# Keeping a 16-bit copy of every weight slab in device memory during the first of three passes

## The chip, the cores and the metric

The kernel runs on eight cores of one Trainium2 chip. Each core computes one of the eight prompt requests and sixteen of the 128 sample requests; no data passes between cores, and every core reads all the weights. The metric is the device time of the slowest core in microseconds (us). A core has the engines PE (TensorE), DVE (VectorE), ACT (ScalarE), POOL (GpSimd) and SP (SyncE), and 16 DMA engines, which work through the queues that SP and POOL fill.

## The reference

One decoder layer, applied to 2048 prompt tokens and 128 sample tokens per core, model width 1024:

```python
x = x + FFN_RES * rmsnorm(swiglu(rmsnorm(x, g1), ff1_w_gate, ff1_w_up, ff1_w_down), g1_post)
mix, ... = token_mixer(rmsnorm(x, g_mix_pre), conv4_buf, lru_h0, conv31_buf, p)   # w_in, two causal convolutions, RG-LRU scan, LayerNorm, w_out
x = x + rmsnorm(mix, g_mix_post)
x = x + rmsnorm(memory_attention(rmsnorm(x, g_mem_pre), mem_k, mem_v, w_q, w_o), g_mem_post)
x = x + FFN_RES * rmsnorm(swiglu(rmsnorm(x, g2), ff2_w_gate, ff2_w_up, ff2_w_down), g2_post)
```

Weights come as 32-bit floats; the FFN's inner width is 2816.

## The kernel before

The tokens are worked off in three passes, and in each pass in two half-streams, a and b. A pass covers 384 tokens of a and 256, 256 and 384 of b; b also carries the 128 sample tokens, in the first pass through the FFN, mixer and attention's queries, in the second from attention's output to the end. Each half goes through four stages: f0 (first FFN: 22 units `gu`, then 8 `dn`), mx (mixer: eight channel steps `fr`/`bk`, a LayerNorm, 8 `out`), at (attention) and f1 (second FFN). Stream m computes the memory keys and values during the first f0; stream s is the sample requests' attention, which lies inside the first pass's f1. The order in which each engine takes the streams is written out by hand (`TURNS`).

Weights don't stay on the core. They pass through `ring`, 12 buffers of 128 x 2048 in 16 bits (512 KB each). One buffer load is a slab. `slab_order` is the order in which PE first uses the slabs; PE waits on `slab_in[n % 12]` before the first matmul with slab n, and halves a and b both read it before it is free. A pass needs 122 slabs: 33 in f0 (`wgu`, `wd`), 48 in the mixer (`win`, `taps`, `wout`; the third of each three `taps` slabs is half as wide), 8 in attention (`wq`, `wo`) and 33 in f1. The first pass also has 8 for stream m (`wk`, `wv`) and 32 for stream s (`kTs`, `vs`), 406 in all. The slabs from 0 to 161 belong to the first pass.

`gpsimd_program` issues all slab loads, in slab order, on POOL's queue (q0): for slab n it waits until slab n - 12 is free (`slab_free`, signalled by PE) and issues one DMA that reads 1 MB of 32-bit floats and writes 512 KB of 16-bit floats; the cast is made by the DMA (L1419). In between it issues loads of sample state (`sample_state`).

`sync_program` issues the other DMAs on SP's queue (q1): the tokens `x_in`, the outputs, and in each mixer step a round trip per half through device memory, in which the result of the long convolution, `Cp`, is written to `cnv_dram` (L1452), waited for (L1454) and read back in another order (L1459). SP takes these strictly in turn. The writes alternate between two buffers `Cp`, and DVE waits for the write of step c - 2 before it fills one again. The LayerNorm after the eighth step (`ln`) waits for the last read, into `TX`, and the `out` units wait for it. Other lines that come up: L552 is the matmul of most groups, L646 and L658 are the mixer's convolutions with `taps`, L713 is the output projection of the mixer.

Of the kernel before, what the change touches and what calls it, by code (L numbers as in the profile page):

```python
# [7 lines left out]
BF16 = mybir.dt.bfloat16  # L8
# [6 lines left out]
NFC = 22  # L15
# [8 lines left out]
J = W // 4  # L24
NRING = 12
NROT = 6
LAG = 19.0
TRIP = 4.0
PAIR = 0.0
# [53 lines left out]
TAGS = ("f0", "mx", "at", "f1")  # L83
# [122 lines left out]
def memory_units():  # L206
    out = [(("m", 0, "kv", "ps", 0), 8 * mm_us(NMEM), [], 80.0, [])]
    for o in range(8):
        out.append((("m", 0, "kv", "k", o), 8 * mm_us(NMEM), [(0, "kv", "wk", o // 2)], 3.5 if o == 0 else 1.0, []))
    for half in range(2):  # L210
        for mc in range(2):
            out.append((("m", 0, "kv", "v", 2 * half + mc), 8 * mm_us(512), [(0, "kv", "wv", half, q) for q in range(2)], 8.0 if half + mc == 0 else 1.0, []))
    return out


def sample_units():
    out = []
    for q in range(NREQ):
        out.append((("s", 0, "at", "ss", q), 0.5, [(0, "at", "ks", q)], 18.0, [(("b", S_IN, "at", "q", 7), 10.0)]))
        out.append((("s", 0, "at", "os", q), 0.7, [(0, "at", "vs", q)], 1.0, []))  # L220
    return out


def last_use(units):
    last = {}
    for sid, us in units.items():
        for key, _, slabs, _, _ in us:
            for s in slabs:
                last[s] = key if sid != "a" else last.get(s, key)
    return last  # L230


def time_table():

    units = {"m": memory_units(), "s": sample_units(), "a": stream_units("a"), "b": stream_units("b")}
    nominal = [u[1] for u in units["a"]]
    last = last_use(units)
    pos = {s: 0 for s in units}
    before = {s: 0.0 for s in units}
    ahead = {"a": 0.0, "b": 0.0}  # L240
    at, number, avail, free = {}, {}, [], {}
    t = 0.0
    while any(pos[s] < len(units[s]) for s in units):
        ready = {}
        for s in units:
            if pos[s] == len(units[s]):
                continue
            key, us, slabs, gap, after = units[s][pos[s]]
            if any(k not in at for k, _ in after):
                continue  # L250
            when = max([before[s] + gap] + [at[k][1] + g for k, g in after])
            n = len(number)
            ok = True
            for sl in slabs:
                if sl in number:
                    when = max(when, avail[number[sl]])
                else:
                    if n - NRING >= 0 and n - NRING not in free:
                        ok = False
                        break  # L260
                    when = max(when, free.get(n - NRING, 0.0) + 5.0, (avail[-1] if avail else 8.0) + 3.3 * (n - len(number) + 1))
                    n += 1
            if ok:
                ready[s] = when
        assert ready, (pos, t)
        now = [s for s in ready if ready[s] <= t]
        if not now:
            t = min(ready.values())
            continue
        if "m" in now or "s" in now:  # L270
            s = "m" if "m" in now else "s"
        elif len(now) == 2:
            s = "a" if ahead["a"] - ahead["b"] < LAG else "b"
        else:
            s = now[0]
        key, us, slabs, gap, after = units[s][pos[s]]
        for sl in slabs:
            if sl not in number:
                n = number[sl] = len(number)
                avail.append(max(free.get(n - NRING, 0.0) + 5.0, (avail[-1] if avail else 8.0) + 3.3))  # L280
        at[key] = (t, t + us)
        t += us
        before[s] = t
        for sl in slabs:
            if last[sl] == key:
                free[number[sl]] = t
        if s in ahead:
            ahead[s] += nominal[pos[s]]
        pos[s] += 1
    return at, last  # L290
# [16 lines left out]
def build_program():  # L307
    nc = bass.Bass("TRN2", target_bir_lowering=False)  # L308
# [40 lines left out]
    for sid in "ab":  # L349
        for i in range(2):  # L350
            cnv_dram[sid, i] = nc.dram_tensor("cnv_%s%d" % (sid, i), [128 * W], F32, kind="Internal").ap()

    at, last = time_table()

    def start(*key):
# [33 lines left out]
    with ExitStack() as st:  # L389
        def sb(name, shape, dt):  # L390
            return nc.alloc_sbuf_tensor(name, list(shape), dt)
# [3 lines left out]
        def sem(name, step=1):  # L395
            every.append(Sig(st.enter_context(nc.semaphore(name)), step))
            return every[-1]
# [34 lines left out]
        ring = [sb("ring%d" % i, [128, 2048], BF16) for i in range(NRING)]  # L432
# [39 lines left out]
        act_norm, act_ffn, act_mix, act_att, act_mem, act_const = [sem("act_" + s) for s in ("norm", "ffn", "mix", "att", "mem", "const")]  # L472
        dve_norm, dve_ffn, dve_mix, dve_att, dve_mem, dve_const = [sem("dve_" + s) for s in ("norm", "ffn", "mix", "att", "mem", "const")]
        slab_in = [sem("slab_in%d" % i, 16) for i in range(NRING)]
        in_vecs, in_zs, in_h0, in_wlru, in_sel, in_mem = [sem("in_" + s, 16) for s in ("vecs", "zs", "h0", "wlru", "sel", "mem")]
        in_gs = [sem("in_gs%d" % i, 16) for i in range(2)]
        in_x = {(sid, q): sem("in_x_%s%d" % (sid, q), 16) for sid in "ab" for q in range(4)}
# [7 lines left out]
        slab_order = []  # L485
# [33 lines left out]
        def tensor_program(pe):  # L519
            del slab_order[:]  # L520
            number = {}
            turn = {"n": 0}
            gone = [None] * NROT

# [14 lines left out]
            def bank(name, sig, *event):  # L539

                b = turn["n"] % NROT
                turn["n"] += 1
# [844 lines left out]
        def gpsimd_program(pool):  # L1387
            def source(si, tag, kind, *i):
                if kind == "gu":
                    return wgu_d[tag][i[0]]  # L1390
                if kind == "wd":
                    return wd_d[tag][i[0]]
                if kind in ("zb", "za"):
                    return win_d[i[0]][:, 2048:4096] if kind == "zb" else win_d[i[0]][:, 0:2048]
                if kind == "tp":
                    return taps_d[i[0]][:, 2048 * i[1]:min(2048 * i[1] + 2048, 5120)]
                if kind == "wv":
                    return wv_d[i[0]][:, 2048 * i[1]:2048 * i[1] + 2048]
                return {"out": wout_d, "wq": wq_d, "wo": wo_d, "wk": wk_d, "ks": kTs_d, "vs": vs_d}[kind][i[0]]

            gs = {"n": 0}

            def sample_state():
                c = gs["n"]
                gs["n"] = c + 1
                if c >= 2:
                    pool.wait_ge(*dve_mix("gsx", c - 2))
                pool.dma_start(out=gsb[c % 2][:].rearrange("p g r t -> p (g r t)"), in_=gs_d[c]).then_inc(*in_gs[c % 2].up(c))

            for n, key in enumerate(slab_order):  # L1410
                src = source(*key)
                if n < 2:
                    pool.wait_ge(*in_x["a", (1, 3)[n]](0))
                if n == 2 * NRING:
                    pool.dma_start(out=sel[:].rearrange("p g x -> p (g x)"), in_=sel_d).then_inc(*in_sel.up("sel"))
                    pool.dma_start(out=wlru[:].rearrange("p h s j -> p (h s j)"), in_=wlru_d).then_inc(*in_wlru.up("wlru"))
                if n >= NRING:
                    pool.wait_ge(*slab_free[n - NRING])
                pool.dma_start(out=ring[n % NRING][:, :src.shape[1]], in_=src).then_inc(slab_in[n % NRING].sem, 16)  # L1419
                if key[0] == S_IN and key[2] == "tp" and key[4] == 0:  # L1420
                    sample_state()


        def sync_program(sp):
# [78 lines left out]
            sp.wait_ge(out_end.sem, 6 * 16)  # L1503

        programs = (tensor_program, scalar_program, vector_program, gpsimd_program, sync_program)
        for program in programs:
            program(Count())
        for s in every:
            s.count, s.counted = 0, True
        with nc.Block() as block:  # L1510
            block.tensor(tensor_program)
            block.scalar(scalar_program)
            block.vector(vector_program)
            block.gpsimd(gpsimd_program)
            block.sync(sync_program)
# [132 lines left out]
```

## Time and profile before

| | us |
|---|---|
| runs | 2145.91 and 2291.12, median 2218.52 |
| profiled execution, device time | 2148.98 |
| its span (slowest core, core 2) | 2147.4 |
| spans of the eight cores | 2121.0 to 2147.4 |
| PE busy | 1856.0 (86%) |
| ACT busy | 1001.4 (47%) |
| DVE busy | 888.7 (41%) |
| POOL's queue, share of the 16 DMA engines | 59.5% |
| mean granted TensorE clock | 0.925 |

All times below are from the start of core 2's span. Read along it, the first pass is f0 to about 255, mixer to 470 with its last steps to 406, attention to 575, f1 to about 768; the second pass's mixer runs its steps from 944 to 1078 and ends about 1140; the third's from 1643 to 1772 and about 1828. The share of the DMA engines is the time that packets took over the time of 16 engines; where packets overlap on an engine it can pass 1. GB/s counts the bytes written at the destination, so a casting load counts with half of what it reads.

### The profile page before, as it was taken

Reading aid. Unit: us, or ns where it says so; the run is one execution under the profiler, and the core shown is the slowest. Engines: PE = TensorE matmul, PEld = TensorE weight load, DVE = VectorE, ACT = ScalarE, POOL = GpSimd, SP = SyncE. Lnnn points to the kernel's source line nnn. Section 1 sums busy time; section 2 is a strip of 40 time slices with the busy share of each in tenths; the row PEclk is TensorE's granted clock in tenths of the full one; section 3 lists DMA queues with packets and bytes.
Section 4 is the critical chain, followed back from the end, with each engine's and each line's share of the span. In section 5 each row is a group of like instructions: output and inputs, shape, how many; then the busy total and the mean of one; then the engine's idle time right before and its main releaser. Section 6 shows DMA issues by size and latency. Waiting matters only on the chain.

```text
span 2147.4 us, 39953 instructions; the slowest of 8 cores (2121.0 to 2147.4 us)
## 1 busy us (share of the span) xinstructions
PE 1856.0 (86%) x13903; PEld 1173.8 (55%) x13904; DVE 888.7 (41%) x2014; ACT 1001.4 (47%) x1789; POOL 220.6 (10%) x420
## 2 busy tenths in 40 slices
PE   6989898749899989987737999999998884989996
PEld 3546466525567756765625556656664552545663
DVE  1220567755342052065645352142116676535213
ACT  2322468757532331257757651242134786765122
POOL 1110011100101120101110001000010110000000
PEclk9999899869999989998968899999998996999998
DMA  9699478835699999657883446576653787424641
GB/s 179 112 165 153 72 128 154 156 72 79 122 169 166 151 179 171 112 84 134 161 149 51 98 94 103 98 148 105 102 83 66 146 162 146 73 46 73 104 70 67
DMA packets 110032, 252.45 MB, mean 118 GB/s; under 512 B 33904, under 2 KB 57328, under 8 KB 109424
## 3 DMA queue, kind: packets, MB, share of 16 engines
q0 software_dynamic: 59904, 208.40, 59.5%
q1 hardware_dynamic: 49936, 41.50, 7.1%
q8 instruction: 119, 1.95, 0.4%
q14 instruction: 73, 0.60, 0.1%
HBM read 437.39 MB, written 22.29 MB: 214 GB/s over the span
## 4 chain that ended last, share of the span: by engine, by line
PE 68%; DMA 12%; DVE 8%; ACT 6%; issue 4%; DVEq 0%; POOL 0%; SPq 0%; ACTq 0%; POOLq 0%
PE ps L552 55%; PE ps L713 4%; DMA ring<-wgu 3%; DMA ring<-taps 2%; DMA cnv_a<-Cp_a 2%; PE ps L574 2%; DMA cnv_b<-Cp_b 2%; PE ps L658 2%; DVE x_b L1115 1%; ACT L846 1%; DMA TX_a<-cnv_a 1%; DVE yg_b L1113 1%; PE ps L567 1%; PE ps L635 1%; PE ps L646 1%
## 5 line engine op out<-in xcount | busy, mean ns | idle before, releaser
L552 PE MATMUL ps<-yg_a,ring 128*128 128x384 bf16 x2976 | 526.7, 334 | 17.2 <-DMA ring<-wgu 10.9
L552 PE MATMUL ps<-yg_b,ring 128*128 128x384 bf16 (+1 forms) x2976 | 456.5, 309 | 5.9 <-ACT TX_a L917 3.3
L552 PEld LDWEIGHTS ps<-yg_a,ring 128*128 128x128 bf16 x2976 | 296.3, 100 | 221.9 <-issue 44.6
L552 PEld LDWEIGHTS ps<-yg_b,ring 128*128 128x128 bf16 x2976 | 290.1, 98 | 151.2 <-issue 9.6
L846 ACT ACT_TABLE_LOAD x171 | 219.4, 1283 | 4.1 <-PEq L308 1.1
L552 PE MATMUL ps<-big_a,ring 128*128 128x384 bf16 x1248 | 216.0, 327 | 2.2 <-DMA ring<-wd 2.2
L552 PE MATMUL ps<-big_b,ring 128*128 128x384 bf16 (+2 forms) x1504 | 201.1, 285 | 2.3 <-DMA ring<-kTs 2.2
L1125 DVE TENSOR_TENSOR big_b<-Cp_b,ps 128x384 bf16<-128x384 f32 (+1 forms) x132 | 67.2, 509 | 299.6 <-PE ps L552 288.0
L898 ACT ACTIVATE Cp_a<-ps 128x384 f32<-128x384 f32 x132 | 64.7, 490 | 252.7 <-PE ps L552 236.6
L1125 DVE TENSOR_TENSOR big_a<-Cp_a,ps 128x384 bf16<-128x384 f32 x132 | 72.5, 553 | 250.1 <-PE ps L552 249.2
L898 ACT ACTIVATE Cp_b<-ps 128x384 f32<-128x384 f32 (+1 forms) x132 | 60.0, 454 | 229.0 <-PE ps L552 213.6
L552 PEld LDWEIGHTS ps<-big_a,ring 128*128 128x128 bf16 x1248 | 122.1, 98 | 80.8 <-issue 3.9
L552 PEld LDWEIGHTS ps<-big_b,ring 128*128 128x128 bf16 x1504 | 129.9, 98 | 63.9 <-issue 3.6
L1113 DVE TENSOR_TENSOR yg_a<-yg_a,rstd_a 128x384 f32<-128x384 f32 x96 | 53.1, 553 | 233.3 <-ACT rstd_a L851 233.3
L881 ACT ACTIVATE sd_a<-ps 128x384 bf16<-128x384 f32 x96 | 47.9, 499 | 203.7 <-PE ps L552 186.1
L1419 POOL DMA_DIRECT2D ring<-wgu x132 | 69.9, 538 | 610.8 <-PE ps L552 455.9
L713 PE MATMUL ps<-big_a,ring 128*128 128x384 bf16 x384 | 81.2, 361 | 34.4 <-ACT big_a L985 34.4
L881 ACT ACTIVATE sd_b<-ps 128x384 bf16<-128x384 f32 (+1 forms) x96 | 43.4, 452 | 101.6 <-PE ps L552 76.3
L713 PEld LDWEIGHTS ps<-big_a,ring 128*128 128x128 bf16 x384 | 40.2, 105 | 72.2 <-issue 52.5
L1419 POOL DMA_DIRECT2D ring<-taps x72 | 38.3, 535 | 353.4 <-PE ps L552 115.0
L1419 POOL DMA_DIRECT2D ring<-wd x66 | 34.9, 532 | 278.9 <-PE ps L552 268.5
L713 PE MATMUL ps<-big_b,ring 128*128 128x384 bf16 (+1 forms) x384 | 59.6, 308 | 0.2 <-ACT big_b L985 0.2
(250 smaller groups left out, 2276.0 us busy)
## 6 DMA issues: line engine op xcount, KB each, us to landing
ring<-wgu POOLq DMA_DIRECT2D x132, 512.0 KB, 10.7
ring<-wd POOLq DMA_DIRECT2D x66, 512.0 KB, 6.4
ring<-win POOLq DMA_DIRECT2D x48, 512.0 KB, 9.7
ring<-taps POOLq DMA_DIRECT2D x48, 512.0 KB, 9.0
ring<-wout POOLq DMA_DIRECT2D x24, 512.0 KB, 11.1
ring<-kTs POOLq DMA_DIRECT2D x16, 512.0 KB, 11.7
ring<-vs POOLq DMA_DIRECT2D x16, 512.0 KB, 11.1
ring<-taps POOLq DMA_DIRECT2D x24, 256.0 KB, 7.5
```

The costliest lines, as they stand in the source:

```text
L552: ins = pe.matmul(out, l, m, start=(k == 0), stop=(k == n - 1))
L567: pe.matmul(ps[g.stat][:, :n], ones[:, :], g.roll[:, d % 2, :n], start=(d == 0), stop=(d == 7)).then_inc(*pe_norm.up("ysum", si, tag, g.si ...
L574: ins = pe.matmul(out, w[:, k, :], g.hT[:, k, :n], start=(k == 0), stop=(k == 7))
L635: ins = pe.matmul(bv[:, f, :jn], sel[:, f, 96 - 32 * p:224 - 32 * p], g.Gp[c % 2][:, p, :jn], start=(p == 0), stop=(p == 3))
L658: ins = pe.matmul(bv[:, f, 0:m], w, g.Y[c % 2][:, f, o:o + m], start=(o == 0), stop=(o == NTAP - 1))
L713: ins = pe.matmul(b[:, :n], sv[:, k, :], g.big[:, k, :n], start=(k == 0), stop=(k == 15))
L846: act.preload_act_table_set(fits[0])
L881: act.activation(out=g.roll[:, d % 2, :n], in_=src, func=AF.Square).then_inc(*act_norm.up("ysq", si, tag, sid, d))
L898: act.activation(out=g.Cp[j % 2][:, :n], in_=ps[bank_of["gate", si, tag, sid, j]][:, :n], func=AF.Silu).then_inc(*act_ffn.up("silu", si, t ...
L1113: dve.tensor_tensor(out=g.yg[:, d, :n], in0=g.yg[:, d, :n], in1=g.rstd[:, :n], op=ALU.mult).then_inc(*dve_norm.up("ygr", si, tag, sid, d))
L1125: dve.tensor_tensor(out=g.big[:, j, :n], in0=g.Cp[j % 2][:, :n], in1=ps[bank_of["up", si, tag, sid, j]][:, :n], op=ALU.mult).then_inc(*dve ...
L1419: pool.dma_start(out=ring[n % NRING][:, :src.shape[1]], in_=src).then_inc(slab_in[n % NRING].sem, 16)
```

## The change

A buffer `cache` in device memory gets a place of 512 KB for each of the 122 weight slabs of a pass. In the first pass, after the load of slab n is issued, POOL handles slab n - 3: it waits until that slab has landed in the ring, and issues a DMA that writes the 16-bit slab to its place. The slabs of streams m and s are left out. Before the load of slab n + 12 into the same buffer, POOL also waits until this write has landed. In the second and third pass the load reads the 16-bit copy (512 KB, no cast) instead of the 32-bit weights, after a wait for the copy's write. Both kinds of DMA are issued on POOL's queue.

```diff
+KEEP = 3
...
+    cache = nc.dram_tensor("cache", [len(kept_at), 128, 2048], BF16, kind="Internal").ap()
...
+        slab_kept = [sem("slab_kept%d" % i, 16) for i in range(NRING)]
...
+            def keep(n):
+
+                key = slab_order[n]
+                if key[0] or key[1:] not in kept_at:
+                    return
+                w = min(2048, source(*key).shape[1])
+                pool.wait_ge(slab_in[n % NRING].sem, 16 * (n // NRING + 1))
+                pool.dma_start(out=cache[kept_at[key[1:]]][:, :w], in_=ring[n % NRING][:, :w]).then_inc(*slab_kept[n % NRING].up(n))
+                kept[n] = kept[key[1:]] = slab_kept[n % NRING].sem, slab_kept[n % NRING].count
+
             for n, key in enumerate(slab_order):
                 src = source(*key)
...
                 if n >= NRING:
                     pool.wait_ge(*slab_free[n - NRING])
+                    if n - NRING in kept:
+                        pool.wait_ge(*kept[n - NRING])
+                if key[0]:
+                    pool.wait_ge(*kept[key[1:]])
+                    src = cache[kept_at[key[1:]]][:, :src.shape[1]]
                 pool.dma_start(out=ring[n % NRING][:, :src.shape[1]], in_=src).then_inc(slab_in[n % NRING].sem, 16)
+                if n >= KEEP:
+                    keep(n - KEEP)
```

`key[0]` is the pass, 0 to 2. No other engine's program changes, nor does the order of slabs.

## Rows read from the trace of the kernel before

**Rows 1.** First line of the page: the span.
```profile
span 2147.4 us, 39953 instructions; the slowest of 8 cores (2121.0 to 2147.4 us)
...
```

**Rows 2.** Busy time by stage: PE, PEld, DVE, ACT, POOL (instructions), clock, DMA share, GB/s.
```profile
...
0.00:60.00 60.00, 39.57 (x202) 19.96 (x202) 11.98 (x32) 14.62 (x30) 6.67 (x16) 1.00 0.88 163
...
133.00:255.00 122.00, 105.58 (x611) 60.34 (x610) 26.07 (x50) 34.51 (x69) 15.85 (x30) 0.92 0.86 136
255.00:406.00 151.00, 136.01 (x1493) 93.75 (x1492) 104.55 (x292) 102.55 (x144) 20.20 (x38) 0.93 0.73 130
...
575.00:650.00 75.00, 67.22 (x570) 44.68 (x568) 33.66 (x76) 32.49 (x70) 14.25 (x27) 0.91 1.02 163
650.00:731.00 81.00, 79.55 (x700) 58.49 (x698) 13.61 (x31) 24.51 (x49) 11.95 (x23) 1.00 0.98 157
...
944.00:1078.00 134.00, 104.66 (x1207) 80.68 (x1206) 77.40 (x204) 95.83 (x142) 17.11 (x32) 0.92 0.73 130
...
1245.00:1626.00 381.00, 367.04 (x2191) 215.09 (x2189) 107.25 (x202) 115.49 (x223) 35.35 (x67) 0.97 0.60 102
1643.00:1772.00 129.00, 112.39 (x1171) 78.25 (x1169) 88.26 (x225) 98.27 (x138) 17.05 (x32) 0.97 0.74 141
...
```

**Rows 3.** Chain that ended last, its longest pieces: start, length, what.
```profile
...
16.89 36.92 DMA ring<-wgu
...
133.77 17.07 DMA ring<-wgu
...
723.35 8.16 DMA ring<-wd
...
1056.70 13.54 DMA cnv_b<-Cp_b
1070.81 3.42 DMA cnv_a<-Cp_a
1074.83 20.55 DMA cnv_b<-Cp_b
1095.99 20.98 DMA cnv_a<-Cp_a
1117.09 2.63 DMA TX_a<-cnv_a
...
1777.63 7.90 DMA cnv_a<-Cp_a
1785.65 16.33 DMA TX_a<-cnv_a
...
```

**Rows 4.** Slab loads (L1419) issued up to 18 us, and their landing.
```profile
...
L1419 POOL DMA_DIRECT2D ring<-wgu x12: 527/580/662, 7.8 to 17.4; - x12
...
DMA to landing us min/median/max: 10.2/23.3/38.9
```

**Rows 5.** Landing of the slab loads issued from 1250 to 1600.
```profile
...
DMA to landing us min/median/max: 5.0/6.0/11.9
```

**Rows 6.** DMA rate in 40 slices from 2100 us on.
```profile
...
GB/s 0 0 0 0 0 0 0 0 0 0 0 0 14 0 0 0 0 0 0 0 0 0 0 0 0 243 370 372 325 0 0 0 0 74 374 369 374 317 145 0
...
```

**Rows 7.** DMA issues from 270 to 406: kind, count, KB, median us to landing.
```profile
...
cnv_a<-Cp_a SPq DMA_DIRECT2D x7, 192.0 KB, 7.0
cnv_b<-Cp_b SPq DMA_DIRECT2D x5, 192.0 KB, 8.8
...
```

**Rows 8.** The same view from 944 to 1078.
```profile
...
cnv_a<-Cp_a SPq DMA_DIRECT2D x7, 192.0 KB, 3.5
...
cnv_b<-Cp_b SPq DMA_DIRECT2D x6, 128.0 KB, 15.8
...
```

**Rows 9.** The last two slab loads issued before 1100, and their landing.
```profile
...
L1419 POOL DMA_DIRECT2D ring<-wq x2: 537/542/547, 1099.1 to 1099.6; - x2
...
DMA to landing us min/median/max: 16.0/17.1/18.1
```

**Rows 10.** Who waited from 944 to 1078: us in total, times, longest.
```profile
...
PE ps L646 <- DMA ring<-taps: 19.6, 5, 6.2
...
```

More of the change, by code:

```diff
@@ L351, in build_program @@
             cnv_dram[sid, i] = nc.dram_tensor("cnv_%s%d" % (sid, i), [128 * W], F32, kind="Internal").ap()
+    kept_at = {}
+    for tag in TAGS:
+        for kind, count in {"mx": (("zb", 8), ("za", 8), ("tp", 24), ("out", 8)), "at": (("wq", 4), ("wo", 4))}.get(tag, (("gu", NFC), ("wd", 11))):
+            for i in range(count):
+                kept_at[(tag, kind) + ((i // 3, i % 3) if kind == "tp" else (i,))] = len(kept_at)
+    cache = nc.dram_tensor("cache", [len(kept_at), 128, 2048], BF16, kind="Internal").ap()
     at, last = time_table()
@@ L1408, in sample_state @@
                 pool.dma_start(out=gsb[c % 2][:].rearrange("p g r t -> p (g r t)"), in_=gs_d[c]).then_inc(*in_gs[c % 2].up(c))
+            kept = {}
+            def keep(n):
[6 more added lines that the diff above has]
+                kept[n] = kept[key[1:]] = slab_kept[n % NRING].sem, slab_kept[n % NRING].count
             for n, key in enumerate(slab_order):
```

## The prediction

> **What bounds the kernel now.** I read the busy time by stage first, then the chain that ended last, then the DMA views of the stretches where that chain names a DMA.
>
> By stage, PE is busy for nearly all of most stretches, with two kinds of hole: the ends of the mixers and the starved part of the first pass. The DMA engines are full only in the first pass: share 0.88 up to 60 us, and 1.02 and 0.98 from 575 to 731. From 1245 to 1626, in the second pass's f1 and the third's f0, it is 0.60 with PE at 367 of 381 us [rows 2]. So the first pass is short of DMA and the long FFN stretches of the later passes are not.
>
> The chain says where this sets the end. It runs through slab loads for 36.9 us at the start, for 17.1 us at 134 and for 8.2 us at 723 [rows 3]. It also names the round trips of the mixer's tail: 13.5, 3.4, 20.6 and 21.0 us from 1056.7 on, and 7.9 and 16.3 us from 1777.6 on [rows 3].
>
> What does a slab cost a full queue? The first 12 loads are issued from 7.8 to 17.4 us and land 10.2 to 38.9 us later [rows 4]: the first not before 18.0, the last at 56.3, so 11 slabs take at most 38.3 us, 3.5 each. From 575 to 650 the queue writes 163 GB/s into the ring: 524,288 bytes / 163 = 3.2 us [rows 2]. I take 3.3 us.
>
> **What the change costs and brings.** *Price of a store and of a 16-bit load.* Nothing in the trace moves 512 KB from the ring to memory, and nothing on POOL's queue moves data without a cast. The nearest rows are the two outputs stored at the end, uncast, on an otherwise empty queue: 370 GB/s in their full slices [rows 6], so 524,288 / 370 = 1.4 us. If a full queue goes by the bytes on its wider side, half of a load's 1 MB gives 3.3 / 2 = 1.65. From below, a store could cost nothing, if writing memory ran beside the loads' reading; from above 3.3, if a packet costs the same whatever it reads. I take 1.5 us for both, near the measured store rate, and keep 1.0 to 2.0 in the range. The two ends 0 and 3.3 are rivals.
>
> *Start, 0 to 60.* PE takes each of the first 12 slabs as it lands. The store of slab n - 3 is issued behind the load of n, so eight stores (slabs 0 to 7) lie ahead of slab 11's load: 8 x 1.5 = 12 us, all on PE's path.
>
> *Rest of f0, 60 to 255.* Six stores (9 to 14) join the loads issued from 72 us on, and eight (23 and later) the burst behind the starved slab at 133.8, 21 us of queue time. The DMA share over 133 to 255 is 0.86 [rows 2], so part is covered; I put down two thirds, 14 us, between 7 and 21.
>
> *Mixer of the first pass, 255 to 406.* A channel step takes about 21 us and loads four and a half slabs, 4.5 x 3.3 = 14.9 us. With 4.5 x 1.5 = 6.8 us of stores the queue has 21.6 us to do in 21. Loads alone would then just keep up. But SP's round trips share the engines. A write that goes through in 2 to 4 us beside an empty queue (2.6 us for a read at 1117.1, 3.4 for a write at 1070.8 [rows 3]) takes 7.0 (a) and 8.8 us (b) here [rows 7], and 15.8 for b's in the second pass [rows 8]. They end with POOL's backlog: the write issued at 1095.99 lands 21.0 us later, at 1117.0 [rows 3], and the last slab load ahead of the pause lands 18.1 us after 1099.6, at 1117.7 [rows 9]. SP does the two trips of a step in turn, so 40% more backlog adds some 6 us a step to 16, and SP has about 3 us a step to spare. I charge 3 us a step over seven steps, 20 us; bounds 0 (the double `Cp` buffer hides it) and 50. In the tail to 470 POOL's wait for slab n - 3 keeps at most about three loads and their stores queued, so the trips stay near their length: 3 us, between -5 and 10.
>
> Here the Trainium skill, "DMA: Bandwidth & Descriptors", section "Queues, rings and completion order", has two rules. By arbitration, each DMA engine takes its queues in turn, packet by packet, so a small write beside a full queue would cost a few packets' time. By completion, the semaphore's increment lands only after every earlier write of that DMA engine, across its queues. The trace's 21.0 us agrees with the second. The first would make the mixer's 20 us into 0; it is in the first rival below.
>
> *f1 of the first pass, 575 to 768.* 33 of its 57 slabs are weights; 33 x 1.5 = 49.5 us of stores. The chain leaves through a slab load at 723 [rows 3] and the share before it is full, so nearly all of it delays PE. I take off 4.5 us: at 650 to 731 PE is at 79.6 of 81 us with a share of 0.98 [rows 2], which leaves it a little ahead of the loads. 45 us; with a store of 1.0 it is 28, with 2.0 it is 61.
>
> Waiting for slab n - 3 before the next load costs nothing where the queue is full: three loads, 10 us, are still queued behind it. POOL's own issue time is no matter either.
>
> The first pass loses 12 + 14 + 20 + 3 + 45 = 94 us.
>
> *Steps of the later mixers.* From 944 to 1078 PE waits 19.6 us for `taps` [rows 10], whose loads come in bursts of five. At 1.5 us each the burst is over in 7 us instead of 15, and b's write of 15.8 us falls to half. What is late next is ACT: busy 95.8 of 134 us, against 98.3 of 129 in the third pass [rows 2], a share of 0.71 and 0.76. With 0.80 as the best that the crossing chains of the two halves allow, the stretches become 120 and 123 us: 14 and 6 us gained. 0.80 is my choice; 0.76 in both would give 8 and 0.
>
> *Tails of the later mixers.* The four trips from 1056.7 on are 58.5 us under a backlog of some 17 slabs. At 1.5 us a slab the queue is empty at about 1080 instead of 1118. The first three trips halve and the last runs alone, in 3 us, once its input is there (shortly after 1078). The read into `TX` starts near 1090 instead of 1117: 25 us gained, bounds 12 and 30. The 24.2 us at 1777.6 halve: 12 us, bounds 5 and 16.
>
> In the FFN stretches of the later passes the loads land after a median of 6.0 us at a DMA share of 0.60 [rows 2, 5] while PE is full, so 16-bit loads bring nothing there. At the second pass's beginning the queue is full, yet the waits name no slab that PE waits for.
>
> The later passes gain 14 + 6 + 25 + 12 = 57 us.
>
> **Sum.** 2149.0 + 94 - 57 = 2186 us. Durations are of the profiled execution of 2148.98 us (span 2147.4 [rows 1]). Of the two runs shown it lies by the lower, 2145.91; their median of 2218.52 takes in 2291.12. The forecast is for an execution like the profiled one.
>
> **Rivals.**
> *The stores are nearly hidden (0.26).* Writing memory goes beside the loads' reading, a store costs 0.7 us or less on the queue, and SP's trips stay as short as turn-taking by packet would make them. For it: in a full queue of casting loads only 163 GB/s reach the ring [rows 2], under half of 370. Against it: the queue is one line of packets for each engine. The 55 stores that count (8 + 14 + 33) then cost 55 x 0.7 = 39, less 7 covered: 32. With all of the 57 us gained that is 2124 us. It decides below a store of about 1 us.
> *The mixer's round trips become the bound (0.25).* The other rival above my forecast: with stores between the loads SP's two trips of a step reach 28 us instead of 16, past the 21 us of a step. Seven steps of 7 us and a longer tail give 55 instead of 23 us: 2218 us. It decides when a's and b's writes pass 10 us each in the first mixer.
> *Packets cost the same whatever they read (0.05).* Then a store is 3.3 us and later loads gain nothing: 55 x 3.3 - 12 + 40 = 210 us, 2359. The stores at 370 GB/s speak against it.
> *The later passes gain much more than the first loses (0.06).* The ends of the queue's delays let each later mixer run as fast as PE could, its busy 104.7 and 112.4 us of 134 and 129 [rows 2]: 29 + 17 + 37 = 83 us, with stores at 0.7 us: 2098 us. It would need ACT at over 0.87 busy.
>
> **How the numbers follow.** Mine has 0.38, its own range 2150 to 2215. A measurement of this kernel tells 2% (43 us) from no change, so slower begins at 2192. Slower: 0.16 of mine, 0.25 and 0.05, 0.46. Same: 0.22 of mine and 0.26, 0.48. Faster, under 2106: 0.06. For the range, a store of 1.0 us (45 instead of 71 us), 5 for the mixer and its tail and 75 gained give 2124; a store of 2.0 (96), 50 for the mixer and 40 gained give 2255. With a tenth left out at either end: 2120 to 2250.
>
> **What would show it.** In the profile after: the 12th slab landing near 68 us instead of 56; bytes on POOL's queue up by 62 MB; the first pass's f1 longer by about 45 us at a DMA share near 1; `cnv` writes over 9 us in the first mixer, under 8 us in the later ones; no wait of PE for `taps` there; the read into `TX` some 12 us after the last `taps` matmuls of the second pass, not 39. I am wrong if the first pass grows by less than 60 us or more than 130, or if the later mixers keep their lengths.

## The result and the profile after

The changed kernel is slower: 1.0359 times the time before, 95% interval 1.0341 to 1.0378. The median is 2222.4 us (before: 2145.4); the profiled execution took 2216.87 us with a span of 2215.3, against 2148.98 and 2147.4. Medians here take in executions in which part of the chip was disturbed; the ratios leave these out, so experiments are compared by ratio.

The page's first line, and its part on DMA queues, DMA busy shares and HBM bytes:

```profile
span 2215.3 us, 40564 instructions; the slowest of 8 cores (2200.8 to 2215.3 us)
...
DMA  9699989995569999834355232324332256122321
...
q0 software_dynamic: 75936, 270.27, 50.9%
...
HBM read 313.66 MB, written 84.16 MB: 180 GB/s over the span
...
```

POOL's queue writes 270.27 MB instead of 208.40, the 62 MB of the stores, and yet takes 50.9% of the DMA engines instead of 59.5%. HBM reads fell from 437.39 to 313.66 MB. The total got cheaper; the DMA digits show where it did not: 8 or 9 in 13 of the first 17 slices (to 941 us), mostly twos to fives after them.

Busy time by stage, columns as in [rows 2], in stretches that answer to those: start, rest of f0, mixer, f1 of the first pass; channel steps of the second mixer; f1 and f0 around the second pass's end; channel steps of the third:

```profile
...
0.00:75.00 75.00, 45.31 (x204) 21.36 (x204) 12.14 (x32) 15.43 (x31) 11.49 (x25) 0.93 0.89 194
155.00:282.00 127.00, 108.10 (x614) 61.06 (x611) 25.63 (x49) 34.79 (x70) 28.77 (x55) 0.91 1.03 211
282.00:465.00 183.00, 144.65 (x1495) 99.53 (x1496) 106.37 (x293) 103.41 (x144) 37.16 (x70) 0.87 0.93 199
658.00:900.00 242.00, 189.13 (x1575) 126.38 (x1575) 60.93 (x140) 66.70 (x144) 49.34 (x93) 0.87 1.03 202
1074.00:1185.00 111.00, 97.01 (x1203) 74.79 (x1202) 76.62 (x206) 95.24 (x142) 17.18 (x32) 1.00 0.52 168
1335.00:1715.00 380.00, 366.09 (x2185) 214.59 (x2184) 107.31 (x202) 115.56 (x222) 35.40 (x67) 0.97 0.33 101
1733.00:1852.00 119.00, 109.51 (x1175) 76.38 (x1173) 86.28 (x220) 96.39 (x137) 16.57 (x32) 1.00 0.50 155
...
```

The mixer of the first pass took 151 us up to its last `taps`, now 183 at a share of 0.93; f1 from 575 to 768 took 193 us, now 242 with PE at 189. The second mixer's steps took 134, now 111, and ACT is busy 95.2 of them, 0.86.

The chain that ended last names other DMAs than in [rows 3]:

```profile
...
13.35 16.33 DMA ring<-wgu
30.75 21.36 DMA ring<-wgu
...
126.28 29.92 DMA ring<-wgu
...
339.32 22.74 DMA cnv_a<-Cp_a
362.58 17.19 DMA cnv_b<-Cp_b
381.06 20.95 DMA cnv_a<-Cp_a
...
468.48 22.98 DMA cnv_a<-Cp_a
492.05 17.57 DMA cnv_b<-Cp_b
...
654.09 20.87 DMA ring<-wgu
...
805.87 21.37 DMA ring<-wd
...
```

In f1 it leaves through one slab load after another (ten pieces from 654 to 879), where before it named one of 8 us at 723. In the first mixer it runs through the writes of the round trips, six of them 16 to 23 us long (three at 453, 461 and 510 took 6.9, 6.4 and 2.8).

The landing of POOL's loads of 16-bit slabs in the later FFN stretch, which answers to [rows 5]:

```profile
...
DMA to landing us min/median/max: 3.5/4.1/7.3
```

4.1 us instead of 6.0. PE is as full as before there (366 of 380 us), so nothing comes of it.

To place the gain and the loss I read in each trace when PE makes its first matmul with certain slabs, and take the difference to before, stage by stage. This table serves all kernels below (us; slowest core of each):

| stage (to slab) | changed | e1 stores only | e3 half stores | e2 waits only | e4 reads only | e5 FFN only | e6 mixer, att | e7 late | e8 tail only | e9 + taps | e11 KEEP 1 |
|---|---|---|---|---|---|---|---|---|---|---|---|
| start (11) | +15 | +16 | +9 | 0 | +1 | +14 | 0 | 0 | 0 | 0 | 0 |
| rest of f0 (41) | +13 | +19 | +10 | +1 | 0 | +13 | -1 | -2 | -1 | -2 | -1 |
| mixer steps (80) | +32 | +28 | +13 | 0 | 0 | +1 | +28 | +27 | 0 | +12 | +31 |
| mixer tail (82) | +16 | +14 | +20 | -2 | -1 | 0 | +19 | +16 | +4 | +9 | +4 |
| attention (105) | -1 | -2 | -4 | -1 | -2 | 0 | 0 | -2 | -5 | -1 | -2 |
| f1 (162) | +56 | +58 | +28 | +3 | -1 | +49 | +3 | -2 | -2 | 0 | -1 |
| **first pass** | **+131** | **+132** | **+75** | **+1** | **-3** | **+77** | **+50** | **+37** | **-3** | **+17** | **+31** |
| second mixer, steps (234) | -24 | -11 | -4 | -3 | -20 | -1 | -23 | -23 | +2 | -22 | -21 |
| its tail (236) | -17 | +1 | -7 | 0 | -18 | -2 | -17 | -17 | -17 | -18 | -17 |
| third mixer, steps (356) | -10 | -3 | +2 | -2 | -8 | -5 | -8 | -9 | -7 | -2 | -8 |
| its tail (358) | -12 | 0 | +1 | +1 | -11 | +1 | -11 | -11 | -13 | -11 | -12 |
| all, to the last slab | +68 | +121 | +66 | -5 | -58 | +69 | -11 | -25 | -39 | -38 | -28 |

The prediction's 57 us for the later mixers answer to the four rows from 234 to 358. Rows under 10 us vary by chip and core as much as by cause, and a slowest core can be unlike the other seven. So here are the rows that the argument rests on once more, now the median length of the stage over all eight cores, against the same before:

| stage (to slab) | changed | e6 | e7 | e8 | e9 | e11 |
|---|---|---|---|---|---|---|
| mixer steps (80) | +31 | +32 | +28 | -1 | +11 | +27 |
| mixer tail (82) | +12 | +13 | +3 | +1 | +5 | +5 |
| second mixer, steps (234) | -17 | -16 | -16 | -1 | -16 | -16 |
| its tail (236) | -17 | -17 | -17 | -17 | -17 | -17 |

The profile accounts for 68 us, the medians differ by 77. The nine between them are two small differences: the profiled execution of the changed kernel is 5.5 us under its median, and the one before is 3.6 us over the median of 2145.4.

### The profile page after: what moved, and what is told of

Same layout as the page of the kernel before. It is cut to its first block, busy times and chain, and to the rows that moved or that the text cites. A ratio compares the mean times of both kernels' runs of the same rounds, so it can differ in the third digit from the quotient of the medians.

```text
span 2215.3 us, 40564 instructions; the slowest of 8 cores (2200.8 to 2215.3 us)
## 1 busy us (share of the span) xinstructions
PE 1880.0 (85%) x13904; PEld 1176.3 (53%) x13904; DVE 890.0 (40%) x2014; ACT 1003.1 (45%) x1789; POOL 286.0 (13%) x542
## 3 DMA queue, kind: packets, MB, share of 16 engines
q0 software_dynamic: 75936, 270.27, 50.9%
HBM read 313.66 MB, written 84.16 MB: 180 GB/s over the span
## 4 chain that ended last, share of the span: by engine, by line
PE 60%; DMA 22%; DVE 7%; ACT 6%; issue 4%; POOL 0%; DVEq 0%; SPq 0%; ACTq 0%; POOLq 0%
PE ps L561 49%; DMA ring<-wgu 10%; DMA cnv_a<-Cp_a 4%; PE ps L722 3%; DMA ring<-wd 3%; PE ps L583 2%; DMA cnv_b<-Cp_b 2%; PE ps L667 1%; ACT L855 1%; DVE x_b L1124 1%; PE ps L576 1%; DMA ring<-vs 1%; DVE yg_b L1122 1%; PE ps L644 1%; ACT big_a L994 1%
## 5 line engine op out<-in xcount | busy, mean ns | idle before, releaser
L561 PE MATMUL ps<-yg_a,ring 128*128 128x384 bf16 x2976 | 537.1, 339 | 36.9 <-DMA ring<-wgu 32.1
L1445 POOL DMA_DIRECT2D ring<-cache x244 | 129.3, 530 | 1133.4 <-PE ps L561 694.3
L561 PE MATMUL ps<-big_a,ring 128*128 128x384 bf16 x1248 | 224.4, 336 | 21.6 <-DMA ring<-wd 21.6
L1134 DVE TENSOR_TENSOR big_b<-Cp_b,ps 128x384 bf16<-128x384 f32 (+1 forms) x132 | 67.2, 509 | 330.0 <-PE ps L561 312.0
L722 PE MATMUL ps<-big_a,ring 128*128 128x384 bf16 x384 | 81.8, 363 | 39.2 <-ACT big_a L994 39.2
L1428 POOL DMA_DIRECT2D cache<-ring x122 | 65.8, 539 | 369.2 <-DMA ring<-wgu 142.2
L1122 DVE TENSOR_TENSOR yg_b<-yg_b,rstd_b 128x384 f32<-128x384 f32 (+1 forms) x96 | 48.9, 509 | 22.2 <-ACT rstd_b L860 22.1
## 6 DMA issues: line engine op xcount, KB each, us to landing
ring<-wgu POOLq DMA_DIRECT2D x44, 512.0 KB, 17.3
```

The source lines that it names most:

```text
L561: ins = pe.matmul(out, l, m, start=(k == 0), stop=(k == n - 1))
L722: ins = pe.matmul(b[:, :n], sv[:, k, :], g.big[:, k, :n], start=(k == 0), stop=(k == 15))
L1122: dve.tensor_tensor(out=g.yg[:, d, :n], in0=g.yg[:, d, :n], in1=g.rstd[:, :n], op=ALU.mult).then_inc(*dve_norm.up("ygr", si, tag, sid, d))
L1134: dve.tensor_tensor(out=g.big[:, j, :n], in0=g.Cp[j % 2][:, :n], in1=ps[bank_of["up", si, tag, sid, j]][:, :n], op=ALU.mult).then_inc(*dve ...
L1428: pool.dma_start(out=cache[kept_at[key[1:]]][:, :w], in_=ring[n % NRING][:, :w]).then_inc(*slab_kept[n % NRING].up(n))
```

## The experiments

**e1: stores without the 16-bit loads.**

```diff
-                if key[0]:
-                    pool.wait_ge(*kept[key[1:]])
-                    src = cache[kept_at[key[1:]]][:, :src.shape[1]]
```

> The changed kernel with its stores of the first pass, but the second and third pass load the 32-bit weights as before; the copies are never read. In the profile of the changed kernel PE comes to slab 162, the first of the second pass, 131 us later than before, and the whole kernel is 68 us longer in its span. Theory A (a store takes DMA queue time, the first pass pays for it, the later passes earn about 63 us back through the shorter loads of their mixers): 2146 + 131 = 2277 us, slab 162 again about 131 us late, and no stretch after it shorter than before. Rival D (the later passes are shorter for another reason, such as the shifted phase of the two halves): time near the changed kernel's 2222 us.

Measured: 1.0601 (1.0558 to 1.0644), median 2272.4 us. Slab 162 is 132 us late, as in the changed kernel, and little comes back. The loss is the stores', all of it in the first pass.

**e2: the wait without the store.**

```diff
-                pool.dma_start(out=cache[kept_at[key[1:]]][:, :w], in_=ring[n % NRING][:, :w]).then_inc(*slab_kept[n % NRING].up(n))
-                kept[n] = kept[key[1:]] = slab_kept[n % NRING].sem, slab_kept[n % NRING].count
```

The later passes load the 32-bit weights, as in e1.

> As before, with only one thing of the change: after the load of slab n in the first pass POOL waits until slab n - 3 has landed, then goes on. No store, no 16-bit copy. Theory A (the stores' queue time is what costs): 2146 us, within 5. Rival B (the wait costs: it caps the loads in flight at three or four, where the kernel before had up to eleven queued, so that the DMA engines run dry or PE's next slab comes late): most of the first pass's 131 us, at least 40: 2186 to 2277 us.

Measured: 0.9991 (0.9971 to 1.0011). Waiting for slab n - 3 costs nothing; rival B falls.

```profile
...
575.00:650.00 75.00, 67.84 (x560) 44.75 (x559) 34.17 (x76) 30.88 (x67) 12.31 (x24) 0.86 1.03 165
650.00:731.00 81.00, 78.53 (x691) 57.52 (x688) 13.19 (x30) 24.26 (x49) 12.14 (x23) 1.00 0.95 152
...
```

The same stretches of f1 as in [rows 2], from this kernel: share 1.03 and 0.95, PE 67.8 and 78.5, where they were 1.02 and 0.98, 67.2 and 79.6. Three or four loads in flight fill the queue as well as eleven.

**e3: stores of half the bytes, in as many packets.** The second and third pass load 32-bit weights, as in e1.

```diff
-                w = min(2048, source(*key).shape[1])
+                w = min(2048, source(*key).shape[1]) // 2
```

> As the stores-only kernel, but each store writes only the first half of every row (256 KB instead of 512 KB in the same 128 packets of half the size); the later passes load the 32-bit weights. Theory A, by bytes: about half of the stores-only loss, 2146 + 66 = 2212 us, somewhat less where the stores now find a gap (2195 to 2215). Rival C (a store costs by its packets and its completion in device memory, not by its bytes): the full loss, 2277 us.

Measured: 1.0296 (1.0247 to 1.0345), median 2210.6 us, half of e1's loss. In f1, where the queue is full, 33 stores cost 58 us at 512 KB and 28 at 256 KB: about 1.75 and 0.85 us each. At the start eight cost 16 and 9. A store costs by its bytes.

**e4: 16-bit loads almost without stores.** The later passes read ten stored slabs in turn instead of their own weights, so what they compute isn't the reference's.

```diff
+            few = [41, 42, 43, 44, 45, 46, 48, 49, 50, 51]
...
-                if key[0] or key[1:] not in kept_at:
+                if n not in few:
...
-                pool.dma_start(out=cache[kept_at[key[1:]]][:, :w], in_=ring[n % NRING][:, :w]).then_inc(*slab_kept[n % NRING].up(n))
+                pool.dma_start(out=cache[few.index(n)][:, :w], in_=ring[n % NRING][:, :w]).then_inc(*slab_kept[n % NRING].up(n))
...
-                    pool.wait_ge(*kept[key[1:]])
-                    src = cache[kept_at[key[1:]]][:, :src.shape[1]]
+                    src = cache[n % 10][:, :src.shape[1]]
```

> The other half of the change nearly alone: ten slabs (41 to 51 but two, loaded where the first pass's queue has gaps) are stored, and every load of the second and third pass reads one of these ten 16-bit copies, in turn, instead of its own weights, so its output is not the reference's. Sizes, order and waits of the later loads are those of the changed kernel. Theory A: the first pass as before (ten stores in gaps, 0 to 5 us), the later passes 63 us shorter in their mixers: 2146 - 63 = 2083 us, up to 2090. Rival E (the later gain exists only because the first pass had been delayed, or is partly made up of other effects): less than 40 us gained, over 2106 us.

Measured: 0.9749 (0.9719 to 0.9780), median 2091.0 us. The first pass is as before, the mixers gain 20 + 18 + 8 + 11 us, FFNs and attention nothing. e1 and e4 together, +6.0% and -2.5%, make the change's +3.6%: its halves add up.

**e5 and e6: FFN slabs only; mixer and attention slabs only.**

```diff
-                if key[0] or key[1:] not in kept_at:
+                if key[0] or key[1:] not in kept_at or key[1] not in ("f0", "f1"):     # e5; ("mx", "at") in e6
...
-                if key[0]:
+                if key[0] and key[1:] in kept:
```

> The change for the slabs of the two FFNs alone (66 of 122): stored in the first pass, loaded in 16 bits later; the slabs of mixer and attention are neither stored nor loaded in 16 bits. Theory A (FFN stores cost 14 + 13 us in f0 and 57 us in f1, all in stretches where PE waits for slabs; FFN loads of the later passes hide behind PE anyway): 2146 + 84 = 2230 us, nothing of it given back. Rival F (the later gain comes from all slabs, FFN ones among them, in proportion, 66 of 122): 2146 + 84 - 35 = 2195 us.

> The change for the slabs of mixer and attention alone (56 of 122). Theory A: the first pass loses what the changed kernel lost from 255 to 470, some 30 us in the channel steps and 16 in the tail, and no more; the later passes gain the whole of what the reads-only kernel gained, 55 us: 2146 + 48 - 55 = 2139 us, range 2125 to 2150. Rival F: gain in proportion, 26 us: 2168 us.

Measured: e5 1.0354 (1.0291 to 1.0416), e6 0.9981 (0.9953 to 1.0008). The FFN slabs cost 77 us in the first pass and bring nothing. The 48 mixer slabs and 8 of attention bring the whole gain and cost 50. Rival F falls in both. e6 can't be told from no change: its first mixer loses 47 us of the 59 that the later ones gain.

**e7: the stores of `wout` and `wq` after the convolution's last round trip of a, no `wo`.**

```diff
+                if key == (0, "at", "wo", 0):
+                    pool.wait_ge(*c_in["a", 1](0, 7))
+                    for m in range(n):
+                        if slab_order[m][2] in ("out", "wq"):
+                            keep(m)
...
-                if n >= KEEP:
+                if n >= KEEP and slab_order[n - KEEP][2] not in ("out", "wq"):
```

> As the mixer-and-attention kernel, but the attention output slabs (wo) are left out, and the 12 stores of the mixer's output slabs and of wq are issued not 3 slabs later but together, once half a's last read of the convolution has landed, where the DMA engines go idle until about 495 us. Theory A, with round trips in the tail lengthened by the queue they share: the tail's loss of 16 us goes, the steps' 30 stay, the gain of 55 stays: 2146 + 32 - 55 = 2123 us. Rival G (the tail is late because of what the steps before it lost, not because of its own stores): as the mixer-and-attention kernel, 2139 us.

Measured: 0.9930 (0.9907 to 0.9953), 0.5% or 11 us under e6. On the slowest core the first mixer's tail still loses 16 us although its own stores are gone from it, as rival G said. That core is the exception (one other lost 8 us, the rest at most 5). Over the eight cores the tail's loss fell from 13 us in e6 to 3 here, and these 10 us are about what the whole gained. So most of the tail's loss comes from the stores issued in it, and rival G holds for the rest at most.

**e8: as e7, with only these 12 slabs kept.**

```diff
-                if key[0] or key[1:] not in kept_at:
+                if key[0] or key[1:] not in kept_at or key[2] not in ("out", "wq"):
```

> Only the 12 slabs of mixer output and wq are kept, stored as in the late-store kernel when the DMA engines are idle; all other loads are as before. Theory A: nothing lost in the first pass (0 to 3 us); in the later passes the round trips of the two tails no longer stand behind 32-bit loads, of the 17 + 11 us that the reads-only kernel gained in the two tails most comes: 2146 - 22 = 2124 us, range 2115 to 2132. Rival H (the backlog that holds the trips up is that of the steps' own slabs, taps and win): under 8 us gained, 2138 us or more.

Measured: 0.9855 (0.9801 to 0.9909), median 2109.5 us: 1.5% faster than before, clear of its interval, though less than the 2% that the prediction set for a change. The first pass loses nothing and both tails gain what they gained in e4. Rival H falls. The DMA rate in 40 slices from 462 to 477 us of this kernel, when the stores land:

```profile
...
GB/s 373 313 328 332 341 358 371 350 339 371 415 437 426 415 404 426 426 415 416 419 401 406 388 390 432 397 413 445 387 431 386 390 423 438 404 371 295 197 33 0
...
```

On a queue without loads the stores run at some 410 GB/s, 524,288 / 410 = 1.3 us each, near the output stores of [rows 6]. Among casting loads the same store cost 1.75. The Trainium skill, "DMA: Bandwidth & Descriptors", section "Anatomy of one DMA — SWDGE (gpsimd) path", gives 436 GB/s for the part that grows with size; for 512 KB that makes an estimate of 1.2 us, close to the first number and a third below the second.

**e9: e8 with the 24 `taps` slabs, stored 3 slabs after their load.**

```diff
-                if key[0] or key[1:] not in kept_at or key[2] not in ("out", "wq"):
+                if key[0] or key[1:] not in kept_at or key[2] not in ("tp", "out", "wq"):
```

> The tail-only kernel (which took 0.9855 of the time before) with the 24 taps slabs kept too, each stored 3 slabs after its load. Per channel step of the first mixer 2.5 slabs of stores, at 1.75 us some 4.4 us, join 14.9 us of loads in a step of 21. Theory A (the queue has room for them, and PE's waits for taps in the later mixers go): first pass 5 to 12 us longer, later steps 14 us shorter: 2146 - 31 - 5 = 2110 us. Rival J (the round trips of the convolution stand behind every added store, and SP has 3 us a step to spare): first pass 20 us or more longer, 2125 us or more.

Measured: 0.9839 (0.9809 to 0.9869), median 2106.4 us. The second mixer's steps gain 22 us with only `taps` in 16 bits, as much as with all slabs. What PE waited for from 944 us to the end of these steps (us in total, times, longest), the first line of each list, e8 and then e9:

```profile
...
PE ps L655 <- DMA ring<-taps: 14.2, 3, 6.4
...
```

```profile
...
PE ps L570 <- ACT yg_b L875: 4.6, 7, 1.7
...
```

The 14.2 us for `taps` are gone; the longest wait left is for ACT, 4.6 us. The first pass pays 17 us, 20 more than e8's, as rival J said, so e9 and e8 can't be told apart.

**e10: e8, and 25 slabs of the steps copied from memory to memory in the gaps.**

```diff
+                for key in todo[:count]:
+                    src = source(*key)
+                    pool.dma_start(out=cache[kept_at[key[1:]]][:, :src.shape[1]], in_=src).then_inc(*copied.up(key))
```

> The tail-only kernel, and the 25 slabs of the channel steps 3 to 7 get their 16-bit copy not from the ring but by a DMA of their own from the 32-bit weights to the copy, memory to memory with a cast, issued in the three stretches of the first pass where the DMA engines have room: 7 behind slab 52 (gap near 250 to 276 us), 9 behind the late stores (to 495 us), 9 one by one among the loads up to slab 102. Theory A (what costs is queue time while PE or SP needs the queue, so bytes moved in gaps are free, even 1 MB read for each): 22.5 slabs at 3.3 us are 74 us of queue time in gaps of about 100, the first pass 0 to 8 us longer, the later steps some 20 us shorter than in the tail-only kernel: 2146 - 31 - 17 = 2098 us, down to 2090. Rival K (the copies disturb the loads of the sample attention and the start of f1): 2115 us or more.

Measured: 0.9895 (0.9851 to 0.9938), median 2126.6 us. Its interval and e8's overlap; when PE comes to the last slab, the median of the eight cores is 26 us ahead of the kernel before, where e8's is 39. The steps gained their 23 and 10 us, but from slab 80 to slab 101 PE lost 28 us on the slowest core, where e8 lost 1. The first seven copies landed 4.6 us apart (272.0 to 299.7), not 3.3, and the loads issued behind them came late. Rival K holds. On the slowest core its size is unclear: this core and one other were 14 us late before the first copy, at a granted clock of 0.84 and 0.85 from 68 to 250 us where the other six have 0.95. Over the eight cores the median loss from slab 82 to 105 is 22 us.

**e11: e7 with KEEP = 1.**

> The late-store kernel with KEEP = 1 instead of 3: POOL waits for the slab just loaded, stores it, then loads the next, so at most two loads and a store are queued ahead of a round trip, where it was three or four loads and their stores. Rival J for the 41 us that this kernel's first mixer lost (the round trips stand behind POOL's queue and SP becomes the bound): trips of the first mixer fall from 16 to 23 us towards 10, the mixer's loss to 20 to 30 us, the whole 8 to 20 us shorter than the late-store kernel, 2115 us or less. Theory L (the first mixer is bound by the queue's capacity, 22 us of transfers for a step of 21): no gain, and with 2 us of latency exposed for each slab rather a loss, 2130 us or more.

Measured: 0.9901 (0.9874 to 0.9928), 0.3% under e7, within the intervals. SP's issues in the first mixer, first the changed kernel, then e11 (start, length of the issue, line, what):

```profile
...
339.32 0.33 SPq L1480 DMA_DIRECT2D cnv_a<-Cp_a  x1
362.12 0.37 SPq L1487 DMA_DIRECT2D yg_a<-cnv_a  x1
362.58 1.05 SPq L1480 DMA_DIRECT2D cnv_b<-Cp_b  x1
379.83 0.37 SPq L1487 DMA_DIRECT2D yg_b<-cnv_b  x1
...
381.06 0.65 SPq L1480 DMA_DIRECT2D cnv_a<-Cp_a  x1
402.08 0.37 SPq L1487 DMA_DIRECT2D yg_a<-cnv_a  x1
...
```

```profile
...
341.84 0.32 SPq L1485 DMA_DIRECT2D cnv_a<-Cp_a  x1
349.08 0.37 SPq L1492 DMA_DIRECT2D yg_a<-cnv_a  x1
349.61 0.39 SPq L1485 DMA_DIRECT2D cnv_b<-Cp_b  x1
358.41 0.37 SPq L1492 DMA_DIRECT2D yg_b<-cnv_b  x1
...
371.02 0.32 SPq L1485 DMA_DIRECT2D cnv_a<-Cp_a  x1
...
441.18 0.32 SPq L1485 DMA_DIRECT2D cnv_a<-Cp_a  x1
462.06 0.37 SPq L1492 DMA_DIRECT2D TX_a<-cnv_a  x1
...
```

A read-back is issued when the write before it has landed. In the changed kernel these writes take 22.8, 17.3 and 21.0 us, and from 339 to 510 us SP waits for nothing but landings: there it is the bound. In e11 the first two take 7.2 and 8.8 us, and SP waits for work from 360 to 371. From the issue of a write to that of its read-back it is 13.7 to 15.2 us in the steps of the changed kernel (the means of the eight cores), 12.7 to 15.1 in e7, 8.9 to 10.2 in e11 and 7.5 to 10.9 before the change.

So e11 brings the trips of the steps back to their old length, and yet the steps lose 31 us on the slowest core and 27 over the eight, against 27 and 28 in e7. Long trips alone aren't what costs the steps. That e11 trades them for the latency that each slab now exposes is likely, but no run shows it, and what share the trips and the full queue have in the changed kernel's 32 us is open. The tail's loss fell from 16 to 4 us on the slowest cores, but over the eight cores it is 5 us, against 3 in e7, and the tail's own writes are still as long (20.9 us at 441). The tail thus gained nothing from KEEP = 1.

## Why the prediction was wrong

The direction of the change was forecast and the time lies inside the range, but the loss is 3.6% where I gave 1.7%; in the profiled executions it is 68 us where I gave 37. The mixer of the first pass accounts for 25 of the 31 us between them and f1 for 11; the start adds 2 net of f0, attention takes 1 off, and the later mixers gained 6 more than forecast. The first pass grew by 131 us, just past the 130 that I had named as a sign of being wrong. By steps:

*Start, 12 us:* 15. *Rest of f0, 14 us:* 13. The positions of the stores were right.

*The price of a store, 1.5 us:* 1.75 among casting loads (e1, e3), 1.3 alone (e8). I took it near the idle queue's row [rows 6] although every place that cost something had a full one; half of the casting load, 1.65, was the nearer row and stood beside it. *f1, 45 us:* 56. At 1.75 the 33 stores are 58 us, and the 4.5 us that I took off for PE's lead did not show.

*Mixer, 20 us for the steps and 3 for the tail:* 32 and 16 (31 and 12 over the eight cores). This is the step that failed most. I let SP's trips grow by 3 us a step, and let POOL's wait for slab n - 3 keep them short in the tail. The charge doesn't follow from its own working either: 16 us of trips in a step of 21 leave 5 us to spare, not 3, so 6 us more would have cost 1. Writes grew from 7.0 and 8.8 us [rows 7] to

```profile
...
cnv_a<-Cp_a SPq DMA_DIRECT2D x6, 192.0 KB, 13.1
cnv_b<-Cp_b SPq DMA_DIRECT2D x5, 192.0 KB, 13.2
...
```

and the second rival had given just that condition, both past 10 us, with 55 us for mixer and tail and 2218 us for the whole; measured are 48 us and 2222. Its figures fit; its cause is not shown, as e11 leaves the share of the trips open. In the tail three or four loads and their stores were enough to keep the writes at 17 to 23 us. e7 puts most of the tail's loss on the stores issued in it, for which I had charged 3 us.

*What makes a trip long.* I put it down to the completion rule: the write would land only with POOL's backlog. The packets in the trace say otherwise. These are SP's issues before the change around the write of 21.0 us that I had read so, then packets, MB and share of the two queues from 1099 to 1111 us:

```profile
...
1095.47 0.36 SPq L1459 DMA_DIRECT2D big_b<-cnv_b  x1
1095.99 0.45 SPq L1452 DMA_DIRECT2D cnv_a<-Cp_a  x1
1117.09 0.36 SPq L1459 DMA_DIRECT2D TX_a<-cnv_a  x1
...
```

```profile
...
q0 software_dynamic: 508, 1.85, 93.1%
q1 hardware_dynamic: 467, 0.12, 7.1%
...
```

SP's queue sends about one packet for each one of POOL's. The read of b was issued ahead of the write, and it comes as 512 packets of 256 bytes, 32 for each DMA engine; they run from 1099.8 to 1113.3 us. The write's own 128 packets of 1,536 bytes, 8 for each engine, start at 1110.9 and end at 1116.3, and SP goes on at 1117.1. So 4 of the 21 us pass before SP's first packet, 16.5 go into 40 turns, each beside a slab packet of 0.4 us on average, and less than 1 is left for a completion that is held back. The changed kernel shows the same at 362.6, where the read of a is 512 packets of 384 bytes:

```profile
...
q0 software_dynamic: 683, 2.12, 83.7%
q1 hardware_dynamic: 630, 0.35, 13.9%
...
```

That is from 366 to 378 us; the read's packets end at 377.9, the write's at 379.3, and SP goes on at 379.8. The Trainium skill, "DMA: Bandwidth & Descriptors", section "Queues, rings and completion order", is the one that the prediction names: the trace agrees with its arbitration rule, by packets in turn, and the 21.0 us don't bear out its completion rule. What I had wrong was the count, 40 packets for each engine and not a few. A read-back in fewer, larger packets would be the thing to try; no run here does.

*Later mixers, 57 us:* 63 in the trace, 24 + 17 + 10 + 12 against 14 + 25 + 6 + 12. The steps gained more: ACT went to 0.86 busy, not 0.80. Over the eight cores the four are 17, 17, 7 and 13 us, some 53 in all, so the sum was close; the second mixer's tail gained 17 where I gave 25. In the tail the read into `TX` starts 9 us after PE comes to the last `taps` slab (1193.9 against 1184.6), close to the 12 that I gave, but I hadn't asked what is late next. The chain shows it, from 1200 to 1211 us of the changed kernel:

```profile
...
1200.27 0.55 DVE TX_a L1229
...
1205.76 0.56 DVE TX_a L1239
1206.48 1.03 DVE TX_a L1257
...
1209.56 0.54 DVE csum_a L1273
1210.10 0.57 DVE qsum_a L1279
...
```

These are DVE's last recurrence steps and the LayerNorm sums behind them. The chain names them where it named DMAs before, so they are what probably holds the gain at 17. Trips in the second mixer's steps, which answer to [rows 8]:

```profile
...
ring<-cache POOLq DMA_DIRECT2D x26, 512.0 KB, 6.0
...
cnv_a<-Cp_a SPq DMA_DIRECT2D x7, 192.0 KB, 2.6
...
cnv_b<-Cp_b SPq DMA_DIRECT2D x6, 128.0 KB, 6.2
...
```

15.8 us became 6.2, and PE's 19.6 us for `taps` [rows 10] are no longer in the list of waits. e4 shows that this gain stands by itself, and e5 that nothing comes from the FFN slabs, as forecast.

*The wait for slab n - 3 at nothing:* right (e2). *The stores nearly hidden* and *packets at one price* fell with e3.

## What to carry to other kernels

A cache of converted weights is worth what its later loads save on the path, slab by slab, and costs what its stores delay: of the slabs and places tried, only 12 of 122 had both a gain (the tails) and a free place for the store, and they alone turn +3.6% into -1.5%. Before adding traffic to a queue, look at what shares the engines with it and is done strictly in turn; a round trip of 7 us may be the next bound. Count the packets of such a trip, and of what stands ahead of it on its own queue, and give each one a turn beside a packet of the full queue. Price a transfer by rows of a queue in the state that it will meet, full or idle.

## What the runs showed of the hardware

Among casting loads a plain 512 KB store costs 1.75 us of queue time and goes by bytes, not packets; alone it costs 1.3. A DMA from memory to memory with a cast costs 4.6 us for 1 MB read and 512 KB written, 1.3 us more than the load into the ring that reads as much. Two queues on the same engines send packets about one for one (467 beside 508 in 12 us), whatever their size, so a write of 192 KB behind a read of 512 small packets took 21.0 us (1095.99) and 17.3 us (362.58) beside a full queue, and landed within 1 us of its last packet. At most three or four casting loads in flight fill the queue as well as eleven (e2: 0.9991).
